# A two-layer gated trunk on eight cores: sample's attention state loaded early as bf16, the first scores behind the fifth unit's queries and keys, sample's gating rows later

### What does this kernel compute?

```python
def sgu_mixer(u, v, norm_g, w_s, b_s):
    vn = layernorm(v, norm_g)                    # vn of the sample is an output (new_sgu_v_sample)
    s = einsum('gij,bnjgc->bnigc', tril(w_s), vn) + bias
    return u * s, vn

def gla_scan(q, k, v, log_a, s0):                # s0: zeros for the prompt, state_gla for the sample
    # per block i: bc = cumsum(log_a) in the block
    att = einsum('bhid,bhjd,bhijd->bhij', qi, ki, decay)
    o = einsum('bhij,bhjv->bhiv', att, vi) + einsum('bhid,bhdv->bhiv', qi * exp(bc), S)
    S = exp(blast)[..., None] * S + einsum('bhjd,bhjv->bhdv', kdec, vi)

def mixer_layer(x, c, pool_hist, gla_state, pos0, lp):     # D = 1024, two layers
    h = rmsnorm(x, pre_g) * (1.0 + scale) + shift
    a, g_a, u, v_b, g_b, q, k, v_c, g_c, z_lr, g_m = split_cols(h @ w_in)
    y_a = pool_mixer(a, ...) * silu(g_a)                   # A, 512 columns
    y_b = sgu_mixer(u, v_b, ...) * silu(g_b)               # B, 512 columns
    log_a = log_sigmoid(z_lr @ wa2 + ba) / 16
    y_c = rmsnorm(gla_scan(q, k, v_c, log_a, gla_state), gla_g) * silu(g_c)   # C, 4 heads, 128 x 256
    m = gm_a * (y_a @ w_oa) + gm_b * (y_b @ w_ob) + gm_c * (y_c @ w_oc)
    x = x + gate * rmsnorm(m @ w_out, post_g)
```

### What was edited?

The sample's state is also loaded as bf16 into Sb2 by a casting DMA of GpSimd's queue at the start of stage C, and Sb2 gets a place of its own (1024 bytes more of SBUF for each partition). The cast on GpSimd goes; T2 is loaded in f32 as before, for the state's update. In the step of tile 0, TensorE computes queries and keys of unit 4 ahead of the scores. VectorE computes the sample's gating rows (vs), which are an output, behind the first unit of stage B's second loop and no longer ahead of it.

```diff
@@ -35,7 +35,7 @@
 WA_O = CO_O + 14336
 SC_O = WA_O + 51200
 EX_O = SC_O + 10240
-ARENA_B = EX_O + 8192
+ARENA_B = EX_O + 9216
 
 
 def esize(dt):
@@ -277,8 +277,6 @@
         zpt = [Region(arena, CO_O - 1024, CO_O)([128, 512], BF16), r([128, 512], BF16)]
         r = Region(arena, MT_O, CO_O)
         T2 = r([128, 4, 256], F32)
-        r = Region(arena, MT_O + 6144, CO_O)
-        Sb2 = r([128, 4, 256], BF16)
         r = Region(arena, SC_O, EX_O)
         Tf = r([128, 4, 256], F32)
         Sb = r([128, 4, 256], BF16)
@@ -288,6 +286,7 @@
         ycb = [r([128, 1024], BF16) for _ in range(2)]
         junkc = [r([128, 256], BF16) for _ in range(2)]
         zf = r([128, 512], F32)
+        Sb2 = r([128, 4, 256], BF16)
         r = Region(arena, EX_O, ARENA_B)
         wa2f = r([128, 512], F32)
         wa2p = r([128, 512], BF16)
@@ -583,14 +582,23 @@
             mm8(pe, banks[b][:, 0:Wd], lambda k: wz[:, k, :], lambda k: hT[:, k, c0:c0 + Wd]).then_inc(
                 *ev("pe_C", "C.full.z", l, bi))
 
+        def pe_C_qk(pe, l, u):
+            bi, h, c0, Wd, tl = unit(u)
+            for nm in ("q", "k"):
+                b = fill(pe, "six", ("C." + nm, l, u), ("C." + nm, l, u))
+                mm8(pe, banks[b][:, 0:Wd], lambda k: W[l, nm][:, k, h * 128:(h + 1) * 128],
+                    lambda k: hT[:, k, c0:c0 + Wd]).then_inc(*ev("pe_C", "C.full." + nm, l, u))
+
         def pe_C(pe, l):
-            wq, wk, wv = W[l, "q"], W[l, "k"], W[l, "vc"]
+            wv = W[l, "vc"]
             turn["six"] = 0
             for name in ("q", "k", "vc"):
                 pe.wait_ge(*at("w", l, name))
             pe.wait_ge(*at("wa2s", l))
             for s in range(-5, NTILE):
                 t = s
+                if t == 0:
+                    pe_C_qk(pe, l, s + 4)
                 if 0 <= t < NTILE:
                     R = TILES[t][1]
                     kt_, qt_ = ktb[t // 4 % 2][:, t % 4, :, 0:R], of_tile(qtb, t)
@@ -601,13 +609,8 @@
                     for h in range(4):
                         ins = pe.matmul(o[0:R, h, 0:R], lhsT=kt_[:, h, :], rhs=qt_[:, h, :], start=True, stop=True)
                     ins.then_inc(*ev("pe_C", "C.full.at", l, t))
-                u = s + 4
-                if 0 <= u < NU:
-                    bi, h, c0, Wd, tl = unit(u)
-                    for nm, wx in (("q", wq), ("k", wk)):
-                        b = fill(pe, "six", ("C." + nm, l, u), ("C." + nm, l, u))
-                        mm8(pe, banks[b][:, 0:Wd], lambda k: wx[:, k, h * 128:(h + 1) * 128],
-                            lambda k: hT[:, k, c0:c0 + Wd]).then_inc(*ev("pe_C", "C.full." + nm, l, u))
+                if 0 <= s + 4 < NU and t != 0:
+                    pe_C_qk(pe, l, s + 4)
                 if 0 <= t < NTILE:
                     pe.wait_ge(*at("C.at", l, t))
                     pe.wait_ge(*at("C.v", l, t, 1))
@@ -1181,6 +1184,15 @@
             dve.scalar_tensor_tensor(out=wa2s, in0=wa2f, scalar=parts[:, 2:3], in1=wa2s, op0=ALU.mult,
                                      op1=ALU.add).then_inc(*ev("dve_wa2", "wa2s", l))
 
+        def dve_vrows(dve, l):
+            st, pv = stB[16 % 3], banks[bank("B.v", l, 16)]
+            dve.wait_ge(*at("B.vn", l, 16))
+            dve.tensor_scalar(out=vs[0:TS, :], in0=pv[0:TS, :], scalar1=st[0:TS, 6:7], scalar2=st[0:TS, 8:9],
+                              op0=ALU.subtract, op1=ALU.mult).then_inc(*ev("dve_B", "B.vs", l))
+            dve.wait_ge(*at("B.vs", l))
+            dve.tensor_tensor(out=vs[0:TS, :], in0=vs[0:TS, :], in1=sgug_bc[0:TS, :], op=ALU.mult).then_inc(
+                *ev("dve_B", "B.vg", l))
+
         def dve_B(dve, l):
             dve.wait_ge(*at("small", l))
             for step, s, t in steps(NTILE, (1, 0)):
@@ -1202,19 +1214,13 @@
                     dve.wait_ge(*at("B.rstd", l, t))
                     dve.scalar_tensor_tensor(out=st[0:R, 9:10], in0=st[0:R, 6:7], scalar=-1.0, in1=st[0:R, 8:9],
                                              op0=ALU.mult, op1=ALU.mult).then_inc(*ev("dve_B", "B.nmr", l, t))
-                    if t == 16:
-                        dve.wait_ge(*at("A.pool", l, 3))
-                        dve.wait_ge(*at("A.full.o", l, 3))
-                        dve.wait_ge(*at("B.vn", l, t))
-                        dve.tensor_scalar(out=vs[0:R, :], in0=pv[0:R, :], scalar1=st[0:R, 6:7], scalar2=st[0:R, 8:9],
-                                          op0=ALU.subtract, op1=ALU.mult).then_inc(*ev("dve_B", "B.vs", l))
-                        dve.wait_ge(*at("B.vs", l))
-                        dve.tensor_tensor(out=vs[0:R, :], in0=vs[0:R, :], in1=sgug_bc[0:R, :], op=ALU.mult).then_inc(
-                            *ev("dve_B", "B.vg", l))
             for it in range(20):
                 bi, g = divmod(it, 4)
                 c0, Wd, tl = BLOCKS[bi]
                 n, R = len(tl), TILES[tl[-1]][1]
+                if it == 0:
+                    dve.wait_ge(*at("A.pool", l, 3))
+                    dve.wait_ge(*at("A.full.o", l, 3))
                 if it == 0 and l == 1:
                     for t in range(NTILE - NXO, NTILE):
                         dve.wait_ge(*at("O.store", 0, t))
@@ -1238,6 +1244,8 @@
                 dve.wait_ge(*at("B.silu", l, it))
                 dve.tensor_tensor(out=ycat[:, 4 + g, c0:c0 + Wd], in0=tB[it % 2][:, 0:Wd], in1=sgb[it % 2][:, 0:Wd],
                                   op=ALU.mult).then_inc(*ev("dve_B", "B.y", l, it))
+                if it == 0:
+                    dve_vrows(dve, l)
 
         def dve_gc(dve, l, hf, it):
             bi, cc = divmod(it, 4)
@@ -1296,7 +1304,6 @@
                         dve.wait_ge(*at("C.zero", l, 1) if t == 0 else at("C.el", l, 3))
                     elif t == 16:
                         dve.wait_ge(*at("C.S0", l))
-                        dve.wait_ge(*at("C.S", l, 15))
                     else:
                         dve.wait_ge(*at("C.S", l, t - 1))
                         dve.wait_ge(*at("C.T", l, t - 1, 3))
@@ -1503,6 +1510,10 @@
 
         def pool_C(pool, l):
             pool.wait_ge(*at("B.sgu", l))
+            if l == 1:
+                pool.wait_ge(*at("O.t", 0, 16, 1))
+                pool.wait_ge(*at("C.full.o", 0, 16, 1))
+            pool.dma_start(out=Sb2, in_=sgla[l].rearrange("h d v -> d h v")).then_inc(*evd("sb2", "C.S", l, 15))
             for s in range(-5, NTILE):
                 u, t = s + 4, s
                 if 0 <= u < NU:
@@ -1525,9 +1536,6 @@
                     if 0 <= t < 15:
                         pool.wait_ge(*at("C.S", l, t))
                     pool_zsplit(pool, l, (s + 7) // 4)
-                if t == 15:
-                    pool.wait_ge(*at("C.S0", l))
-                    pool.tensor_copy(out=Sb2, in_=T2).then_inc(*ev("pool_C", "C.S", l, 15))
 
         def pool_A(pool, l, load_to):
 
```

### Where does the old version spend its time?

The page is one execution under the profiler, slowest core; times in us unless marked ns, Lnnn a source line. Parts: engine busy times, 40 slices in busy tenths (PEclk is TensorE's granted clock), DMA queues, the critical chain, the costliest instruction groups (busy, mean ns, idle before and its releaser), DMA issues.

```text
span 1632.1 us, 27905 instructions; the slowest of 8 cores (1620.3 to 1632.1 us)
## 1 busy us (share of the span) xinstructions
PE 1518.5 (93%) x8674; PEld 734.5 (45%) x8674; DVE 876.9 (54%) x1632; ACT 642.5 (39%) x1492; POOL 344.7 (21%) x410
## 2 busy tenths in 40 slices
PE   4788999999899999999877999999989999999997
PEld 1244444555444444444433444445544444444443
DVE  1266575677534444444678756667764344443455
ACT  5173614666432222222556253366653222222244
POOL 0010012555200101000443000155541000100036
PEclk9898999999999999999999999999999999999999
DMA  8944413222908366252965023312277004313057
GB/s 257 197 95 63 61 24 58 41 40 54 141 19 113 40 103 74 43 78 27 226 220 111 1 33 55 52 28 46 52 108 102 1 2 64 44 23 52 1 178 249
DMA packets 156655, 129.58 MB, mean 79 GB/s; under 512 B 63540, under 2 KB 144004, under 8 KB 155488
## 3 DMA queue, kind: packets, MB, share of 16 engines
q0 software_dynamic: 80368, 56.99, 25.9%
q1 hardware_dynamic: 76144, 70.81, 15.7%
HBM read 151.87 MB, written 19.78 MB: 105 GB/s over the span
## 4 chain that ended last, share of the span: by engine, by line
PE 77%; DVE 8%; ACT 5%; issue 4%; DMA 4%; POOL 1%; SPq 1%; DVEq 0%; ACTq 0%; POOLq 0%
PE bank L354 71%; DMA arena<-w_in 2%; DMA arena<-ada_w 1%; PE bank L620 1%; PE bank L622 1%; DVE arena L1278 1%; DVE arena L1382 1%; PE bank L628 1%; DVE arena L1196 1%; DVE arena L1394 1%; DVE arena L1415 1%; DMA arena<-sgla 1%; DVE arena L1366 1%; ACT arena L876 1%; ACT arena L879 1%
## 5 line engine op out<-in xcount | busy, mean ns | idle before, releaser
L354 PE MATMUL bank<-arena 128*128 128x512 bf16 (+2 forms) x7456 | 1393.2, 346 | 15.8 <-DVE arena L1235 5.2
L354 PEld LDWEIGHTS bank<-arena 128*128 128x128 bf16 (+1 forms) x7456 | 634.7, 99 | 719.6 <-issue 49.0
L1348 DVE TENSOR_TENSOR arena<-bank,arena 128x512 f32<-128x512 f32 (+1 forms) x240 | 142.6, 598 | 319.5 <-PE bank L354 312.9
L933 ACT ACTIVATE arena<-bank 128x512 f32<-128x512 f32 (+1 forms) x240 | 125.1, 522 | 445.7 <-PE bank L354 243.5
L1586 POOL TENSOR_TENSOR arena<-arena 128x1024 f32<-128x1024 f32 (+1 forms) x34 | 84.6, 2490 | 154.8 <-DVE arena L1366 88.3
L1520 POOL TENSOR_SCALAR arena<-arena 128x256 bf16<-128x256 f32 x120 | 108.6, 921 | 40.2 <-DVE arena L1310 40.2
L1250 DVE TENSOR_TENSOR arena<-arena,bank 128x512 bf16<-128x512 bf16 (+1 forms) x80 | 46.0, 593 | 65.8 <-ACT bank L844 65.8
L1455 POOL DMA_DIRECT2D arena<-w_oa x8 | 6.1, 766 | 317.4 <-PE bank L354 317.4
L844 ACT ACTIVATE bank<-bank 128x512 f32<-128x512 f32 (+1 forms) x80 | 39.4, 508 | 70.9 <-PE bank L354 70.9
L1394 DVE SCALAR_TENSOR_TENSOR arena<-bank,arena 128x512 f32<-128x512 f32 (+1 forms) x68 | 47.9, 745 | 34.5 <-ACT arena L980 34.5
L1470 POOL DMA_DIRECT2D arena<-w_in x22 | 19.7, 900 | 213.1 <-PE bank L354 114.6
(11 more groups left out here) (147 smaller groups left out, 1159.0 us busy)
## 6 DMA issues: line engine op xcount, KB each, us to landing
arena<-w_in POOLq DMA_DIRECT2D x22, 1024.0 KB, 15.2
arena<-xin SPq DMA_DIRECT2D x32, 512.0 KB, 11.7
arena<-w_in POOLq DMA_DIRECT2D x24, 512.0 KB, 14.5
arena<-ada_w SPq DMA_DIRECT2D x8, 1024.0 KB, 13.6
arena<-ada_w POOLq DMA_DIRECT2D x8, 1024.0 KB, 15.0
x1s<-arena SPq DMA_DIRECT2D x16, 512.0 KB, 4.7
arena<-x1s SPq DMA_DIRECT2D x16, 512.0 KB, 6.5
y<-arena SPq DMA_DIRECT2D x16, 512.0 KB, 3.7
```

Of the source, the lines that this page charges most:

```text
L354: ins = pe.matmul(out, lhsT=lhs(k), rhs=rhs(k), start=(k == 0), stop=(k == n - 1))
L933: act.activation(out=gsg[i][:, 0:Wd], in_=banks[bank("M.g", l, dm, bi, i)][:, 0:Wd], func=AF.Sigmoid).then_inc(*ev("act_M", "M.sig", l, dm ...
L1348: dve.tensor_tensor(out=t_, in0=p, in1=gsg[i][:, 0:Wd], op=ALU.mult).then_inc(*ev("dve_M", "M.mul", l, dm, bi, i))
```

### How fast was the old version?

| what | value |
|---|---|
| median of 3 runs | 1698.85 us |
| the 3 runs | 1630.55, 1822.74, 1698.85 us |
| the profiled execution's own time | 1633.63 us |
| its span on the slowest core (5) | 1632.1 us |
| spans of the 8 cores | 1620.3 to 1632.1 us |
| TensorE busy | 1518.5 us (93%) |
| VectorE, ScalarE, GpSimd busy | 876.9, 642.5, 344.7 us |
| chain that ended last | PE 77%, DVE 8%, ACT 5%, issue 4%, DMA 4% |

### What was predicted before the run?

TensorE, busy 93% of the span, was taken to set the end with its short waits. Savings of 5 + 2.8 less 1.2, about 6.5 us off the profiled 1632, went with a likeliest time of 1627 us, range 1613 to 1698.

### Did it help?

The edit hardly moved the run time (-0.25%).

The changed kernel takes 1629.83 us (median of 20 runs) against 1634.06 us before (20 runs): ratio 0.9975, interval 0.9967 to 0.9982, which is 4.1 us less (0.25% of 1634 us; 2.9 to 5.4 by the interval). Some executions are disturbed and run longer, as two of the three behind the 1698.85 us shown above; the medians given here include them, the ratios and their intervals leave them out.

A forecast was written before the change was run, and what follows sets the result against it.

The forecast's parts named there:

- The sample's state: Sample tile, each layer: first matmul stops waiting for the cast, about a microsecond of mask wait stays; saves 4.5 to 5.5 us.
- The first scores: Start of stage C: queries and keys fill the wait before the scores; saves 2.8 us in layer 0, nearly nothing in layer 1.
- The gating rows: Stage B's second loop: later rows free a bank later, delaying the third unit's spatial matmul; costs 0.6 us per layer, 1.2 in all.
- the strongest way to the other side: Gating stage: one 2.8 us wait, clock halved behind it in both layers, weight loads disturbing sample tile; about 1637; no separate chance.

### Why was the prediction right in sign, and where its terms were mis-sized?

The change moves three things, and the forecast was a small gain, 6.5 us or 0.4%. Measured were 4.1 us, ratio 0.9975 (0.9967 to 0.9982). The gain has two causes of about the same size, and a loss takes more than half of them back. TensorE no longer waits for the cast of the sample's state: from the end of tile 15 to the first gates, the traces of the eight cores show 1.36 us less in layer 0 and 1.54 in layer 1 in the mean, and with this part made alone the same stretch fell by 3.2 us in all (that kernel's time, ratio 0.9989 with an interval of 0.9965 to 1.0012, cannot tell). The new order of the first scores gives 2.7 us, of which most was clock. The later gating rows lengthen stage B by 3.4 us. Measured against the forecast, the traces miss 2.2 us by the gating rows and about 2 us by the state; 1.8 us that nobody forecast came in elsewhere.

**The sample's state.** The forecast set 4.5 to 5.5 us, from the wait for the cast (6.6 us over both layers) less the wait for the mask that would stay. That the mask was the next limit was right, and a wait for it is there. Its size was taken too small: about 1 us was forecast and 1.49 us in layer 0 and 1.31 in layer 1 were measured on every core, since the matmul starts 0.60 and 0.46 us after the mask's end. The wait that went was taken from the slowest core: core 5 had waited 3.24 and 3.32 us for the cast, but four of the eight cores only 1.95 to 2.16 us in each layer, and the mean was 2.5 and 2.6. On core 5 in layer 0 other things moved too: the eight gate matmuls behind took 3.03 us before, at a granted clock of 0.57, and 1.90 after, which the forecast had not counted, while 0.57 us for the transposed keys came new and the wait for VectorE's closing chain grew from 0.79 to 1.45 us. So this term was 3.7 us on core 5 and 2.9 in the mean.

**The first scores.** Forecast 2.8 us in layer 0 and nearly nothing in layer 1; measured 2.60 and 0.09. With this part alone the kernel took 1632.81 us, ratio 0.9981 (0.9969 to 0.9993), and layer 0 had the same 2.61 us on all cores. The reading of two parts was right: a wait of 2.57 us ahead of the scores gave way to one of 1.30 behind them, and the 16 matmuls of queries and keys, which had taken 5.30 us behind that wait (granted clock 0.65 from 283 to 287 us), took 3.92 at 1.00.

**The gating rows.** This is the step that failed in size. The forecast was that the rows, behind the first gated product, hold a PSUM bank longer and so delay the third unit's spatial matmul, for 1.2 us over both layers; the clock was left out of the sum. The order of events was as forecast, and the waiting grew by no more than that, about 1 us. But the matmul now waited in one piece of 2.79 us in layer 0 (3.45 in layer 1), and the next matmuls ran at half clock:

```profile
205.00:209.00 4.00, 4.00 (x12) 1.51 (x11) 3.45 (x6) 0.60 (x1) 0.00 (x0) 0.57 0.92 170
```

(the clock is the third figure from the end, 0.57, in a row of stretch, then busy time of TensorE, its weight load, VectorE, ScalarE and GpSimd). That is 1.7 us more in layer 0, on every core. In layer 1 three of the eight cores had such a spell in the kernel before already (stage B 65.10 us on those, 63.41 on the others; 65.31 on all after), so the mean there grew by 1.27 us only. The prediction had named this half clock, in both layers, as the strongest way to the other side, together with a sample tile disturbed by early weight loads, for 1637 us in all. The clock fell as it said; the sample tile got shorter, and the time was not 1637. By the Trainium skill, page "TensorE: Matmul & The Clock Gate", Part 1, the gate has only two levels, half and full; the trace agrees, as stage B of layer 1 in the kernel before has two lengths 1.7 us apart (63.41 and 65.10). What makes the part dear is the Silu in front of the rows: with the rows two instructions earlier, ahead of the wait for the Silu, the wait was 0.86 us in layer 0, the clock stayed full there, and the kernel took 1624.94 us, ratio 0.9943 (0.9926 to 0.9960). The Silu itself stands behind a table load of 1.28 us; the Trainium skill, page "ScalarE: Activation LUTs", section "What ACT_TABLE_LOAD costs", gives 1283 ns for it, and the trace agrees. The section adds 1380 ns of drain to each switch of table; here the activation ahead of the load ended at 200.58 us and the load began at 200.60, so no such drain shows.

**The sum.** The terms (2.90 and 2.69 less 3.45) make 2.1 us, and the spans of the eight cores fell by 4.0 us in the mean. Of the 1.8 us that lie outside the three stretches, 0.2 stand at the end of the kernel and belong to the early state (the four kernels that have it show them, the other three don't); the rest is left unexplained, and that the total came as near to 6.5 us as it did is in part luck. That 1629.83 us lies in the range of 1613 to 1698 says little, since its top was set by the spread of only three runs. The parts don't simply add: with the gating part alone the kernel took 1635.66 us, ratio 1.001 (0.9998 to 1.0022), and stage B's 2.17 us in layer 0 were met by 1.67 us less in stage C, where the spell of half clock behind the first scores was then gone. With the gating part left out of the change the three stretches sum to 5.6 us less than before, yet the time was 0.9974 (0.9963 to 0.9985), the same as with it. How much of the 3.4 us of stage B reaches the end is therefore open between nothing and about 2 us; the kernel with the rows ahead of the Silu shows that a better place of them does reach it.

### What carries over to other kernels?

When work on a side engine is moved later, look at what it then stands behind, here a Silu after a table load, and at the PSUM bank it holds: the fill that needs that bank is where the price appears. Replace a cast on the path by an early casting load, but read off the next two releasers before pricing it, here the mask and the closing chain of VectorE. Where a wait of TensorE is followed by matmuls at half clock, price the spell (1.7 us here) as a term with a chance of its own, and look at the neighbouring stages too: a spell that comes in one can be gone from the next. And read a wait on all cores before pricing it: the slowest core's 6.6 us for the cast were 5.1 us in the mean.

### What did the runs show of the hardware that I had not expected?

The same waits are not always followed by the same clock. The timeline of TensorE in the kernel before, stage B of layer 1, first core 3, then core 5:

```profile
987.51 0.38 PE L557 MATMUL bank<-arena 128*128 128x128 bf16 x4 [0.94 <-DVE arena L1209]
990.04 5.30 PE L354 MATMUL bank<-arena 128*128 128x512 bf16 x16 [2.14 <-DVE arena L1235]
```
```profile
989.62 0.38 PE L557 MATMUL bank<-arena 128*128 128x128 bf16 x4 [0.94 <-DVE arena L1209]
992.14 3.61 PE L354 MATMUL bank<-arena 128*128 128x512 bf16 x16 [2.14 <-DVE arena L1235]
```

Both stood 0.94 and 2.14 us, and the 16 matmuls behind took 5.30 us on core 3 (granted clock 0.84 from 988 to 992 us and 0.74 from 992 to 996) and 3.61 on core 5 (1.00). Likewise, before the first scores of layer 0 core 5 stood 2.57 us both in the kernel before and with the gating part alone, and the 16 matmuls behind took 5.30 us in the one and 3.62 in the other, whose half-clock spell had come 80 us earlier. An earlier spell is not needed for that: with the early state alone, core 6 stood 2.58 us before the same scores and its 16 matmuls took 3.62 us, without a spell in stage B (63.13 us), while on the other seven cores stage C kept its length. Why one comes and another does not, no run here shows. The Trainium skill, page "TensorE: Matmul & The Clock Gate", Part 1, says that the gate's watch runs free and does not start anew with the kernel; two cores that differ after equal waits agree with that. For a forecast it means that a wait of 2 to 3 us has 1.7 us of clock as a chance, not as a certainty, and that moving code ahead of it can give or take this.
